# A decoder block's last expert: down projection fed in pieces, joined combines, norm per token half

## What was changed

The last expert's w_down, two units of 2 MB, is loaded in five pieces: rows 0-1 and 2-3 of the first unit (1 MB each), then rows 0-1 (1 MB), row 2 and row 3 (0.5 MB each) of the second, every piece with a semaphore of its own. The last activation is turned between the two down units of expert 30, and copied to a buffer of its own (ATL). The last down projection follows piece by piece and sums into bank 0. The combine of expert 30 comes after it and is not read; the combine of expert 31 sums onto it in PSUM, so VectorE adds once for each token half. The final norm works by token half, with the scaling and epsilon inside the square root's activation.

```diff
--- before.py
+++ after.py
@@ -58,6 +58,7 @@
 PERIOD = 2 * PAIR
 ONCE = SLOTS
 FIRST_SLOT = (0, 1, 2, ONCE)
+LAST_ROWS = ((0, 0, 2), (0, 2, 4), (1, 0, 2), (1, 2, 3), (1, 3, 4))
 LOOP_SLOT = tuple((n + 3) % SLOTS for n in range(PERIOD))
 
 OFF_Z, OFF_XBC, OFF_DT, OFF_Q = 0, 1024, 3072, 3088
@@ -317,6 +318,8 @@
         IDB = part(PR, 0, EXPERTS)
         WFC = part(PR, 32, KT)
         XTS = part(ZS, 0, KT, 2, CAP)
+        ATL = part(ZS, 0, 4, P)
+        YSL2 = part(ZS, 512, 512)
         SGA = part(ZS, 1024, 512)
         GBU = part(ZS, 1536, 512)
         LBU = part(HT, 0, 512)
@@ -350,6 +353,7 @@
         ring_full = [sem(f"ring_full{i}") for i in range(STREAM)]
         slot_full = [sem(f"slot_full{i}") for i in range(SLOTS + 1)]
         unit_done = sem("unit_done")
+        last_full = [sem(f"last_full{i}") for i in range(len(LAST_ROWS))]
         x_in = [sem(f"x_in{t}") for t in range(T)]
         proj_free = [sem(f"proj_free{i}") for i in range(3)]
         (rows_in, small_in, late_in, const_done, dve_own, act_own, pool_own, hn_ready, ht_full,
@@ -553,9 +557,15 @@
                 for pos in range(PERIOD):
                     sp.wait_ge(unit_done, units_to(i * 2, pos - SLOTS + 1))
                     load_at(pos, (i % EX4) * 4, ((i + 1) % EX4) * 4, LOOP_SLOT[pos])
-            for n, pos in enumerate((*range(PAIR + 6), PERIOD - 2, PERIOD - 1)):
+            for n in range(PAIR + 6):
                 sp.wait_ge(unit_done, units_to(last * 2, n - SLOTS + 1))
-                load_at(pos, EXPERTS - 4, 0, LOOP_SLOT[n])
+                load_at(n, EXPERTS - 4, 0, LOOP_SLOT[n])
+            for (j, r0, r1), full in zip(LAST_ROWS, last_full):
+                if r0 == 0:
+                    sp.wait_ge(unit_done, units_to(last * 2, PAIR + 6 + j - SLOTS + 1))
+                rows = w_down[0, EXPERTS - 1, 512 * j:512 * j + 512, :].rearrange("(p k) n -> p (k n)", k=4)
+                sp.dma_start(places[LOOP_SLOT[PAIR + 6 + j]][:, D * r0:D * r1], rows[:, D * r0:D * r1]
+                             ).then_inc(full, 16)
             for t in range(T):
                 sp.wait_ge(norm_ready, t + 1)
                 sp.dma_start(out[0, P * t:P * t + P], RJ[:, t]).then_inc(stored, 16)
@@ -1062,15 +1072,17 @@
                         ins = tr(bank(7, 2, T, P)[:, s, t], CPR[:, t, s])
                 ins.then_inc(ct_full, 1)
 
-            def combine(n, s):
+            def combine(n, s, y=YSB, first=True, final=True):
 
                 pe.wait_ge(y_ready, n + 1)
-                pe.wait_ge(o_read, n * 2 + 1)
+                if first:
+                    pe.wait_ge(o_read, n * 2 + 1)
                 for t in range(T):
                     for h in range(2):
                         r = slice(64 * h, 64 * h + 64)
-                        ins = mm(psum[:, 3 + 2 * t + h, :], CTS[r, s, t], YSB[r, :], start=True, stop=True)
-                    ins.then_inc(o_full, 1)
+                        ins = mm(psum[:, 3 + 2 * t + h, :], CTS[r, s, t], y[r, :], start=first, stop=final)
+                    if final:
+                        ins.then_inc(o_full, 1)
 
             pe.wait_ge(h2_ready, 4)
             gather(1)
@@ -1107,6 +1119,8 @@
                 pe.wait_ge(at_ready, pair * 2 + 1)
                 for j in range(DN_U):
                     down(j, *at(4 + j))
+                    if final and j == 0:
+                        act_turned(last * 4 + 4)
 
             def even_half(pair, i, pos):
 
@@ -1135,12 +1149,18 @@
             odd_half(last * 2, last, 0, False)
             even_half(last * 2, last, 0)
             odd_half(last * 2 + 1, last, PAIR, True)
-            combine(last * 4 + 3, 0)
-            act_turned(last * 4 + 4)
             pe.wait_ge(at_ready, last * 4 + 4)
-            for j in range(DN_U):
-                down(j, LOOP_SLOT[PAIR + 6 + j], loop_loads(last, PAIR + 6 + j))
-            combine(last * 4 + 4, 1)
+            for (j, r0, r1), full in zip(LAST_ROWS, last_full):
+                pe.wait_ge(full, 16)
+                w = places[LOOP_SLOT[PAIR + 6 + j]]
+                for r in range(r0, r1):
+                    for h in range(2):
+                        ins = mm(psum[64 * h:64 * h + 64, 0, :], ATL[:, 2 * j + r // 2, 64 * (r % 2):64 * (r % 2) + 64],
+                                 w[:, D * r + 512 * h:D * r + 512 * h + 512], start=(j + r == 0), stop=(j == 1 and r == 3))
+                if r1 == 4:
+                    ins.then_inc(unit_done, 1)
+            combine(last * 4 + 3, 0, final=False)
+            combine(last * 4 + 4, 1, YSL2, first=False)
 
 
         @block.scalar
@@ -1375,13 +1395,13 @@
                 act.wait_ge(g_ready, n)
                 a(SGA, GBU, ACT.Sigmoid, scale=1.702).then_inc(sig_ready, 1)
 
-            def act_in(n):
+            def act_in(n, to=ATS):
                 act.wait_ge(at_full, n)
-                a(ATS.rearrange("p a b -> p (a b)"), psum[:, 7], ACT.Copy).then_inc(at_ready, 1)
-
-            def down_out(units):
+                a(to.rearrange("p a b -> p (a b)"), psum[:, 7], ACT.Copy).then_inc(at_ready, 1)
+
+            def down_out(units, b=2, to=YSB):
                 act.wait_ge(unit_done, units)
-                a(YSB, psum[:, 2], ACT.Copy).then_inc(y_ready, 1)
+                a(to, psum[:, b], ACT.Copy).then_inc(y_ready, 1)
 
             def weights_in(n):
                 act.wait_ge(ct_full, n)
@@ -1415,16 +1435,16 @@
             weights_in(last * 2 + 2)
             act_in(last * 4 + 3)
             sigmoid(last * 4 + 4)
+            act_in(last * 4 + 4, ATL)
             down_out(units_to(last * 2 + 1, 6))
-            act_in(last * 4 + 4)
-            down_out(units_to(last * 2 + 1, 8))
+            down_out(units_to(last * 2 + 1, 8), 0, YSL2)
 
             a(junk[:, 0:1], ss[:, 6:7], ACT.Sqrt)
             for t in range(T):
                 act.wait_ge(final_in, t + 1)
                 a(SQX[:, t], X[:, t], ACT.Square, accum_out=ss[:, t:t + 1]).then_inc(ss_ready, 1)
-            act.wait_ge(lg_ready, 3)
-            a(ss[:, 2:4], ss[:, 0:2], ACT.Sqrt).then_inc(sq_root, 1)
+                act.wait_ge(ss_ready, 3 + t)
+                a(ss[:, 2 + t:3 + t], ss[:, t:t + 1], ACT.Sqrt, scale=1.0 / D, bias=ss[:, 6:7]).then_inc(sq_root, 1)
 
 
         @block.vector
@@ -1914,20 +1934,16 @@
             pair_summed(last * 2, EXPERTS - 2)
             summed(last * 4 + 2)
             gated(last * 4 + 4, units_to(last * 2 + 1, 4), last * (2 * per) + (per + base + 1))
-            summed(last * 4 + 3)
-            for t in range(T):
-                dve.wait_ge(o_full, last * 8 + (t + 9))
+            for t in range(T):
+                dve.wait_ge(o_full, last * 8 + (t + 7))
                 xo = X[:, t].rearrange("p (a b) -> p a b", a=2)
                 v.tensor_tensor(xo, xo, psum[:, 3 + 2 * t:5 + 2 * t, :], ALU.add).then_inc(final_in, 1)
             dve.wait_ge(final_in, T)
-
-            dve.wait_ge(ss_ready, 4)
-            v.tensor_scalar(ss[:, 0:2], ss[:, 0:2], 1.0 / D, EPS, ALU.mult, ALU.add).then_inc(lg_ready, 2)
-            dve.wait_ge(sq_root, 3)
-            v.reciprocal(ss[:, 4:6], ss[:, 2:4]).then_inc(lg_ready, 1)
-            dve.wait_ge(lg_ready, 4)
             dve.wait_ge(wfn_in, 16)
             for t in range(T):
+                dve.wait_ge(sq_root, 3 + t)
+                v.reciprocal(ss[:, 4 + t:5 + t], ss[:, 2 + t:3 + t]).then_inc(lg_ready, 1)
+                dve.wait_ge(lg_ready, 2 + t)
                 v.scalar_tensor_tensor(out=RJ[:, t], in0=X[:, t], scalar=ss[:, 4 + t:5 + t], in1=WFN,
                                        op0=ALU.mult, op1=ALU.mult).then_inc(norm_ready, 1)
```

## What the kernel has to compute

```python
def clamped_swiglu(h):
    x_glu = jnp.minimum(h[..., ::2], SWIGLU_LIMIT)
    x_lin = jnp.clip(h[..., 1::2], -SWIGLU_LIMIT, SWIGLU_LIMIT)
    return x_glu * jax.nn.sigmoid(SWIGLU_ALPHA * x_glu) * (x_lin + 1.0)

# moe_ffn, the sum over experts
    for e in range(N_EXPERTS):
        a = clamped_swiglu(t @ w_gate_up[e] + b_gate_up[e])
        out = out + combine[:, e:e + 1] * (a @ w_down[e] + b_down[e])

# the end of reference()
    x = x + moe_ffn(h, ...)
    return rms_norm(x, final_norm_w)   # x * rsqrt(mean(x * x) + 1e-5) * w
```

## The kernel as it stood

| | |
|---|---|
| median of 3 runs | 1303.49 us (1302.44 to 1305.95) |
| the profiled execution's own time | 1304.99 us |
| its span in the trace | 1303.3 us |
| TensorE busy | 1222.0 us (94%) |
| VectorE, ScalarE busy | 444.3 us (34%), 281.1 us (22%) |
| HBM read | 452.40 MB, mean 348 GB/s over the span |
| expert weights stream | 427 to 430 GB/s in most of the last 26 of 40 slices |
| granted TensorE clock, whole span | 0.992 |

### One profiled run, no edit

How to read it: one execution, slowest core, us unless ns; L and a number is a source line. 1 busy time by engine, 2 the same in 40 slices (tenths; PEclk the granted TensorE clock), 3 DMA queues, 4 the chain that set the end, 5 groups by cost and what they waited for, 6 DMA issues and landing times.

```text
span 1303.3 us, 17482 instructions
## 1 busy us (share of the span) xinstructions
PE 1222.0 (94%) x7089; PEld 654.2 (50%) x7089; DVE 444.3 (34%) x914; ACT 281.1 (22%) x507; POOL 105.4 (8%) x89
## 2 busy tenths in 40 slices
PE   6999998999889999999999989898989999898985
PEld 6999987899853343343333324232323323242321
DVE  6866566665533222222122212122122212122113
ACT  4673437662321000110011101010101101010101
POOL 1301301453500000000000000000000000000000
PEclk9989999999989999999999999999999999999999
DMA  7647433225989999999999999999999999999994
GB/s 225 210 129 227 130 103 124 98 98 161 367 351 367 426 428 428 428 428 430 428 428 428 430 427 428 428 430 427 428 428 429 428 427 429 429 428 428 427 428 210
DMA packets 79964, 454.08 MB, mean 348 GB/s; under 512 B 10160, under 2 KB 53296, under 8 KB 55344
## 3 DMA queue, kind: packets, MB, share of 16 engines
q1 hardware_dynamic: 76960, 451.30, 84.8%
q10 hardware_dynamic: 2960, 2.17, 0.6%
HBM read 452.40 MB, written 1.05 MB: 348 GB/s over the span
## 4 chain that ended last, share of the span: by engine, by line
PE 58%; DMA 31%; DVE 6%; ACT 3%; issue 1%; ACTq 1%; POOL 0%; DVEq 0%; SPq 0%
DMA ring<-in_w_gate_up_dram 28%; PE psum L1032 20%; PE psum L1046 10%; PE psum L746 9%; PE psum L749 5%; PE psum L1021 5%; PE psum L1072 3%; DMA ring<-in_w_down_dram 3%; PE psum L700 2%; DVE WL L1461 2%; ACT WH L1173 1%; PE psum L956 1%; PE psum L1003 1%; PE psum L827 1%; DMA PR<-in_cmp_pos_v_dram 1%
## 5 line engine op out<-in xcount | busy, mean ns | idle before, releaser
L1032 PE MATMUL psum<-ring,ZS 128*64 128x512 f32 x1504 | 355.3, 616 | 13.6 <-DMA ring<-in_w_gate_up_dram 13.5
L1032 PEld LDWEIGHTS psum<-ring,ZS 128*64 128x64 f32 x1504 | 100.0, 134 | 229.7 <-issue 192.4
L1894 DVE TENSOR_TENSOR X<-X,psum 128x1024 f32<-128x1024 f32 x64 | 75.3, 1218 | 387.8 <-PE psum L1072 387.8
L1046 PE MATMUL psum<-ring,HT 128*64 128x512 f32 x784 | 176.3, 596 | 20.4 <-DMA ring<-in_w_down_dram 19.7
L1878 DVE TENSOR_SCALAR ZS<-psum 128x512 f32<-128x512 f32 x32 | 22.1, 692 | 316.3 <-PE psum L1032 316.3
L1032 PE MATMUL psum<-slot,ZS 128*64 128x512 f32 x528 | 123.8, 615 | 2.0 <-DMA slot<-in_w_gate_up_dram 2.0
L1046 PEld LDWEIGHTS psum<-ring,HT 128*64 128x64 f32 x784 | 54.5, 136 | 129.6 <-issue 104.6
L1461 DVE TENSOR_TENSOR WL<-ring,WH 128x2048 fp32r<-128x2048 f32 (+1 forms) x42 | 98.4, 2344 | 56.7 <-ACT WH L1173 56.7
L1380 ACT ACTIVATE HT<-psum 128x512 f32<-128x512 f32 x32 | 19.1, 597 | 324.3 <-PE psum L700 324.3
L1173 ACT ACTIVATE WH<-ring 128x2048 fp32r<-128x2048 f32 (+1 forms) x42 | 78.5, 1874 | 13.1 <-PE psum L749 9.3
L1032 PEld LDWEIGHTS psum<-slot,ZS 128*64 128x64 f32 x528 | 35.7, 134 | 73.3 <-issue 64.6
(11 more groups left out here) (321 smaller groups left out, 1230.1 us busy)
## 6 DMA issues: line engine op xcount, KB each, us to landing
ring<-in_w_gate_up_dram SPq DMA_DIRECT2D x94, 2048.0 KB, 33.8
ring<-in_w_down_dram SPq DMA_DIRECT2D x49, 2048.0 KB, 35.1
slot<-in_w_gate_up_dram SPq DMA_DIRECT2D x33, 2048.0 KB, 33.8
ring<-in_w_in_dram SPq DMA_DIRECT2D x30, 1024.0 KB, 5.5
slot<-in_w_down_dram SPq DMA_DIRECT2D x15, 2048.0 KB, 35.0
ring<-in_w_branch_ssm_dram SPq DMA_DIRECT2D x4, 1024.0 KB, 4.9
ring<-in_w_branch_nsa_dram SPq DMA_DIRECT2D x4, 1024.0 KB, 4.9
ring<-in_w_out_dram SPq DMA_DIRECT2D x4, 1024.0 KB, 4.9
```

The lines of the kernel that those rows point to most:

```text
L1032: ins = mm(psum[64 * (c % 2):64 * (c % 2) + 64, c // 2, :], XTS[:, k, s], every_other_pair(w[:, 2048 * (k % 2):2048 * (k % 2) + 2048], c), ...
L1046: ins = mm(psum[64 * h:64 * h + 64, 2, :], lhs, w[:, at:at + 512], start=(j + hf + k == 0), stop=(j == 1 and hf + k == 2))
L1894: v.tensor_tensor(xo, xo, psum[:, 3 + 2 * t:5 + 2 * t, :], ALU.add).then_inc(o_read, 1)
```

## Measured

Run time stayed within half a per cent, down by 0.4%.

| | before | after |
|---|---|---|
| median | 1303.49 us (1299.47 to 1305.95, 13 runs) | 1299.42 us (1292.89 to 1300.95, 13 runs) |
| profiled execution's own time | 1304.99 us | 1299.42 us |
| its span | 1303.3 us | 1297.7 us |
| tail (see below) | 26.8 us | 22.8 us |

The ratio of the times is 0.996, 95% interval 0.9945 to 0.9976. The medians differ by 4.07 us, or 0.31%. The ratio says a little more because four of the 13 runs of the changed kernel took 1292.9 to 1294.9 us, with a mean granted clock of 0.992 to 0.995, where the other nine took 1298.0 to 1301.0 us at 0.990 to 0.992. By the interval the gain is 0.24% to 0.55%.

What follows compares the result with a forecast made beforehand. The prediction took the kernel's end as bound in turn by the weight stream, TensorE and a serial normalization. Gains of 3.4 us to the combine and 1.1 us in the norm, 4.5 us, turn 1303.49 into 1299.0 us, range 1297.2 to 1301.4.

Steps and rivals of the forecast that it cites:

- TensorE, not the stream, bound the last projection before: Last down projection before the change: TensorE starts it only at 1284.27, is done at 1291.38, 5.3 us behind the stream.
- the turning of the activation would fall into a wait on the stream: Ahead of the last projection: the turning falls into the wait before 1276.48, so the projection can start at 1280.16.
- the older combine (that of the preceding expert), put behind the projection, would hide the copy of the last output: Behind the last projection: the older combine, 1.7 us of issue, hides a copy that cost 0.76 us in the open.
- the projection would end 4.1 us sooner: Last down projection: TensorE keeps up with the landing pieces; the last two products end near 1287.3 instead of 1291.38.
- the first half of the last combine would end 3.4 us sooner: Second combine, first half: ends near 1289.9 instead of 1293.29, 3.4 us gained, as a whole combine moves behind the projection.
- the norm would gain 1.1 us: Final normalization, done per half: its second product ends at 1295.7 instead of 1300.17, 1.1 us more gained.
- The sum of 4.5 us: End of the kernel: 3.4 us by the combine and 1.1 us by the norm, 1303.49 becoming 1299.0 us.
- the 0.3% that the prediction took as its line: Whole time: faster by over 0.3% 0.60, within 0.3% 0.36, slower 0.04; a 0.6 us later last landing brings it under.
- The strongest way to the other side: Last w_down loads: short pieces stream worse, the last lands some 5 us later, giving 1304.5; no chance of its own given.

## Review

### Why the prediction was right, with one term 0.5 us too large

The main cause of the gain: the order of work let TensorE begin the last expert's down projection 4.3 us earlier (3.5 us instead of 7.8 us after the landmark, the start of the preceding expert's second down unit), and the weights, landing in pieces of 1 and 0.5 MB, let it use that time. Neither did it alone. With the pieces put into the kernel before and nothing else, the tail (from the landmark to the end) stayed 26.8 us. With the whole change but units of 2 MB the first half of the last combine (its result for the first 128 tokens) ended 16.2 us after the landmark, against 16.8 us before and 13.9 us with the full change. Together they gained 2.9 us at that point, the norm per token half another 1.05 us between the two traces, and 0.1 us lies behind the norm: the tail of 26.8 us became 22.8 us, and the median 1303.49 us became 1299.42 us.

Point by point:

- That TensorE, not the stream, bound the last projection before: held. Splitting the loads alone changed nothing (ratio 1.0004, interval 0.9994 to 1.0014).
- That the turning of the activation would fall into a wait on the stream: held. It ran in the 1.15 us of idle time that TensorE had ahead of the landmark, and turning later instead cost 0.9 us.
- That the older combine (that of the preceding expert), put behind the projection, would hide the copy of the last output: held. With the combine back in front of the projection the kernel's tail was 1.35 us longer, with the combine between the two units 0.5 us longer, each time with the copy of 0.6 us open in the chain.
- That the projection would end 4.1 us sooner, because TensorE keeps up with the pieces: 3.8 us. The forecast had a start 3.7 us after the landmark and 7.1 us of products without a wait, so an end at 10.8 us. TensorE did start at 3.5 us, but the third piece, put at 7.1 us, landed at 7.4 us and held it for 0.36 us; the 8 products on it and on the two pieces behind it took 3.65 us in all, without a gap, and ended at 11.1 us. The last piece, put at 9.6 us, was taken up at 9.9 us, just as TensorE was ready for it.
- That the first half of the last combine would end 3.4 us sooner: 2.9 us. This is the term that was mis-sized. Of the 0.5 us, 0.3 us is the projection's later end, and 0.2 us is the two combines, 2.80 us from the projection's end to the half result where 2.6 us were forecast. The forecast gave the first of them 1.7 us; between its start and the start of the second lie 1.8 us.
- That the norm would gain 1.1 us: held, 1.05 us between the two traces, and 1.1 us when the norm over both halves together was put back and nothing else. The forecast added the last two products of the norm before as 2.56 us; they took 2.48 us in all, and ended at 1300.09 us instead of 1300.17 us.
- The sum of 4.5 us was 4.05 us in the trace and 4.07 us between the medians; 1299.0 us was forecast and 1299.42 us measured. That trace and medians agree to 0.02 us is chance: the spans of the two profiled executions lie 5.6 us apart, and runs of one kernel scatter by more than the gain. The gain lies close to the 0.3% that the prediction took as its line: it is 0.24% to 0.55% by the interval, so which side of the line it falls on is not settled.
- The strongest way to the other side, that short pieces stream worse, did not come: the last landing came 9.9 us after the landmark with pieces and 9.7 us with units of 2 MB, 0.2 us and not 5 us later. The Trainium skill, "DMA: Bandwidth & Descriptors", section "Anatomy of one DMA — SWDGE (gpsimd) path", fits a fixed 2.0 us to every DMA issued from GpSimd, most of it the wait for the confirmed write; three more DMAs one after the other would pay 6 us by that, an estimate. The loads of this kernel are issued from SyncE, 33 to 35 us ahead of their landing and with others in flight, and here the fixed parts did not add up, as the 0.2 us show.

One detail inside the norm had not been costed. The square root with its scale and bias in the instruction took 0.30 us, where the plain root had taken 0.20 us; it still replaced a separate scaling of 0.17 us on VectorE and two changes of engine. The Trainium skill, "ScalarE: Activation LUTs", section "What ACT_TABLE_LOAD costs", says that an operand given as a pointer per partition adds about 93 ns to an activation; the trace agrees with 0.09 to 0.10 us, the bias being such an operand.

### What to carry to other kernels

At the end of a streamed kernel, compare two moments: when the last bytes land, and when the engine that uses them is free. Here splitting the last loads paid only once the engine was free before they had landed, and freeing the engine paid only as far as the landings let it, so the two had to be tried together: 0 us for the pieces alone, 0.6 us for the order of work alone, 2.9 us jointly. An older product whose operands are long ready was worth most where the engine would otherwise wait for another engine's copy: 1.35 us more than in front of the projection, and 0.5 us more than in the wait on the stream.

### What the runs showed of the hardware

Eight products (16 instructions) over the second unit took 3.65 us whether they read one load of 2 MB or three loads with a semaphore each; waits that were released in time cost nothing on TensorE.

SyncE took 0.33 us to issue each load of 2 MB. Of the five issues of pieces one took 4.24 us (minimum, median and maximum in ns in this row of the changed kernel; the pieces alone in the kernel before show the same 4241):

```profile
L567 SPq DMA_DIRECT2D ring<-in_w_down_dram x5: 327/425/4241, 1244.5 to 1251.1; - x5
```

SyncE had nothing else to issue then, and the last landing moved by only 0.2 us. What held this one issue the runs do not show.

The runs of before and after spread by 6.5 and 8.1 us, and part of it went with the mean granted clock over the span: it was 0.994 in the two quickest of 31 runs of the kernel before (1299.4 and 1299.6 us, median 1303.0 us). In the profiled executions the sags of the clock that TensorE's products felt lie ahead of the changed part. The table by stage of the changed kernel, where the clock is the number before the last two (the DMA share and GB/s), shows two of them, in the stage ahead of the experts:

```profile
320.00:340.00 20.00, 16.26 (x124) 16.03 (x123) 17.21 (x14) 5.40 (x5) 18.86 (x9) 0.91 0.90 368
340.00:360.00 20.00, 20.00 (x172) 20.00 (x170) 4.26 (x4) 7.70 (x18) 3.88 (x3) 1.00 0.87 342
360.00:380.00 20.00, 15.93 (x94) 11.62 (x94) 10.27 (x48) 4.46 (x13) 2.62 (x4) 0.83 0.82 329
```

The kernel before has the same 0.91 and 0.83 there; from 400 us on both show 1.00 until TensorE has done its last product. That product ends at 1294.13 us before and at 1289.67 us after. Behind it, with TensorE idle, the clock falls to the lower level: it is 0.50 (1.2 GHz) from 1300 to 1302 us before and from 1294 to 1296 us after. No product runs then, so none is slower for it, but it enters the mean over the span. None of the quickest runs left a trace, so where they save their 4 to 5 us, and whether a change at the end of the kernel has any part in how often they come, stays open.
